# Layer 1 of a two-layer trunk: the MLP's hidden values turned by VectorE and DMA instead of TensorE

**Profile.** One profiled execution on the slowest core, in us unless ns is written; L12 is line 12 of the kernel. 1 busy time (PEld: TensorE's weight loads), 2 busy tenths in 40 slices (PEclk: granted clock), 3 DMA queues, 4 the chain that ended last, 5 costly groups with the idle time before them and its releaser, 6 DMA issues.

```text
span 487.3 us, 7931 instructions; the slowest of 8 cores (486.2 to 487.3 us)
## 1 busy us (share of the span) xinstructions
PE 478.3 (98%) x3284; PEld 439.7 (90%) x3284; DVE 260.5 (53%) x360; ACT 240.3 (49%) x425; POOL 57.2 (12%) x50
## 2 busy tenths in 40 slices
PE   8999999999999999999999999999999999999995
PEld 5999888889998888899999999999999988888884
DVE  3875675891109758854111212111126689978896
ACT  5956478831256766553131111110125579978872
POOL 0034303131000211222000300000000040000000
PEclk9999999999999999999999999999999999999999
DMA  8933412120033113070699999898986699999931
GB/s 206 328 95 94 172 44 87 43 87 1 0 100 118 44 44 128 10 253 2 178 326 341 336 313 336 277 304 285 263 277 180 129 321 342 343 318 322 335 134 43
DMA packets 27683, 92.10 MB, mean 189 GB/s; under 512 B 3712, under 2 KB 5632, under 8 KB 27648
## 3 DMA queue, kind: packets, MB, share of 16 engines
q1 hardware_dynamic: 27360, 91.45, 58.8%
q10 hardware_dynamic: 288, 0.15, 0.1%
HBM read 91.06 MB, written 0.52 MB: 188 GB/s over the span
## 4 chain that ended last, share of the span: by engine, by line
PE 87%; issue 7%; DVE 2%; POOL 2%; ACT 1%; DVEq 0%; POOLq 0%
PE acc L1472 13%; PE acc L1401 13%; PE acc L1232 6%; PE acc L1233 5%; PE acc L1234 5%; PE acc L1212 4%; PE acc L1214 4%; PE acc L1213 4%; PE acc L1273 3%; PE acc L1295 3%; PE acc L1376 3%; PE acc L1496 3%; PE acc L1536 3%; PE acc L1534 3%; PE acc L1535 3%
## 5 line engine op out<-in xcount | busy, mean ns | idle before, releaser
L849 DVE TENSOR_TENSOR w_lob<-w_rawb,w_hib 128x1024 fp32r<-128x1024 f32 x66 | 77.1, 1230 | 4.3 <-ACT w_hib L591 4.3
L591 ACT ACTIVATE w_hib<-w_rawb 128x1024 fp32r<-128x1024 f32 x66 | 64.1, 1047 | 0.0
L1472 PE MATMUL acc<-hidden,w_rawb 128*128 128x143 f32 x512 | 63.1, 285 | 0.0
L1401 PE MATMUL acc<-mlp_in,w_rawb 128*128 128x143 f32 x512 | 63.0, 284 | 0.0
L1472 PEld LDWEIGHTS acc<-hidden,w_rawb 128*128 128x128 f32 x512 | 62.9, 189 | 0.0
L1401 PEld LDWEIGHTS acc<-mlp_in,w_rawb 128*128 128x128 f32 x512 | 62.8, 189 | 0.0
L679 ACT ACTIVATE logit<-acc,neg_decay_cols,key_scale 128x143 f32<-128x143 f32 (+1 forms) x128 | 47.8, 505 | 12.4 <-PE acc L1273 12.4
L1212 PE MATMUL acc<-w_parts_a,x_gain_parts 128*128 128x384 f32 (+1 forms) x128 | 39.7, 310 | 0.0
L1213 PE MATMUL acc<-w_parts_a,x_gain_parts 128*128 128x384 f32 (+1 forms) x128 | 39.5, 308 | 0.0
L1214 PE MATMUL acc<-w_parts_a,x_gain_parts 128*128 128x384 f32 (+1 forms) x128 | 39.5, 308 | 0.0
L1051 DVE TENSOR_TENSOR hidden<-act_sb 128x286 f32<-128x286 f32 x16 | 9.0, 565 | 53.2 <-ACT act_sb L759 53.2
(11 more groups left out here) (204 smaller groups left out, 980.1 us busy)
## 6 DMA issues: line engine op xcount, KB each, us to landing
w_rawb<-in_weights SPq DMA_DIRECT2D x138, 512.0 KB, 11.5
w_rawa<-in_weights SPq DMA_DIRECT2D x19, 512.0 KB, 3.8
x_stage<-in_x_t SPq DMA_DIRECT2D x6, 512.0 KB, 11.2
w_vg_raw<-in_w_vg SPq DMA_DIRECT2D x8, 200.0 KB, 9.2
x_stage<-in_x_t SPq DMA_DIRECT2D x3, 256.0 KB, 7.1
residual<-in_x_own SPq DMA_DIRECT2D x1, 572.0 KB, 4.0
w_rawk<-in_weights SPq DMA_DIRECT2D x1, 512.0 KB, 13.7
w_rawq<-in_weights SPq DMA_DIRECT2D x1, 512.0 KB, 3.6
```

Of the source, the lines that this page charges most:

```text
L591: act.activation(hi[:, :], raw[:, :], ACT.Copy).then_inc(w_hi, 1)
L849: dve.tensor_tensor(lo[:, :], raw[:, :], hi[:, :].bitcast(F32), ALU.subtract).then_inc(w_lo, 1)
L1401: mm = pe.matmul(bank(2 * (i % 3) + half, QN), slot_of(u)[0][:, k * P:(k + 1) * P], h_t[:, k * QN:(k + 1) * QN], start=(k == 0), stop=(k = ...
L1472: mm = pe.matmul(bank(DN0_BANKS[j % 2], QN), slot_of(u)[0][:, kk * P:(kk + 1) * P], hid[:, k * QN:(k + 1) * QN], start=(k == 0), stop=(k = ...
```

**Starting point.**

| | us |
|---|---|
| time, median of 3 runs | 508.06 (490.25 to 514.89) |
| the profiled execution: its own time | 489.14 |
| the profiled execution: span of the slowest core (core 7) | 487.3 |
| TensorE (PE) busy in it | 478.3 (98%) |
| VectorE (DVE) busy | 260.5 (53%) |
| ScalarE (ACT) busy | 240.3 (49%) |
| GpSimd (POOL) busy | 57.2 (12%) |
| moved by DMA | 92.10 MB, 189 GB/s |

**Reference program.**

```python
D_MODEL, D_FF = 1024, 4096

def sq_relu_mlp(h, w1, w2):
    return jnp.square(jax.nn.relu(h @ w1)) @ w2

for i in range(2):
    h = h + mixers[i](rmsnorm(h, norm_mix[i]))      # 0: attention, 1: pooling
    h = h + sq_relu_mlp(rmsnorm(h, norm_mlp[i]), mlp_w1[i], mlp_w2[i])
return rmsnorm(h, final_norm)
```

**Patch.**

`turn` moves from TensorE to VectorE, which transposes each 32 by 32 block of `hid_nat` by itself into one of four buffers. GpSimd's queue then stores the four strips of 32 partitions to a scratch tensor in device memory (runs of 128 elements) and loads them back with the blocks in their places, into one of two buffers `hid_t`. ScalarE and VectorE take the parts from there. The wait for `inv3_step` on TensorE moves to the last down group; ScalarE and VectorE now do part of their splits ahead of `hid1_part`.

```diff
+SQUARE = 32
+QUARTERS = P // SQUARE
+TURNED = 4
+        hid_turned = [at(f"hidden_squares_turned{i}", [P, HALF], F32, LP + 8 * KB + 2 * KB * i) for i in range(TURNED)]
+        hid_t = [at(f"hidden_turned{i}", [P, HALF], F32, off) for i, off in enumerate((LP + 16 * KB, OT + 6 * KB))]
+        hid_dram = [nc.dram_tensor(f"hidden_scratch{c}", (QUARTERS, SQUARE, QUARTERS, GROUP * SQUARE), F32, kind="Internal").ap()
+                    for c in range(GROUPS)]
+        def turned_in(c):
+            return hid_t[c % 2][:, :].rearrange("p (a f j) -> p f a j", a=QUARTERS, f=GROUP)
+        def hid1_parts(c, part):
+            return hid1[c % 3][:, :].rearrange("p (f h a j) -> p f h a j", f=GROUP, h=2, a=QUARTERS)[:, :, part, :, :]
     # GpSimd
+            def hidden_out(c):
+                gp.wait_ge(turned, c + 1)
+                for a in range(QUARTERS):
+                    rows = hid_turned[c % TURNED][a * SQUARE:(a + 1) * SQUARE, :].rearrange("p (q n) -> p q n", q=QUARTERS)
+                    gp.dma_start(hid_dram[c][:, :, a, :].rearrange("q i n -> i q n"), rows).then_inc(hid_out, 16)
+            def hidden_back(c):
+                gp.wait_ge(hid_out, 16 * QUARTERS * (c + 1))
+                if c >= 2:
+                    gp.wait_ge(hid1_lo, c - 1)
+                gp.dma_start(hid_t[c % 2][:, :], hid_dram[c].rearrange("q i a n -> (q i) (a n)")).then_inc(hid_back[c % 2], 16)
+            for c in range(GROUPS):
+                hidden_out(c)
+                hidden_back(c)
     # ScalarE
             def hid1_part(c):
-                act.wait_ge(turned, c + 1)
+                act.wait_ge(hid_back[c % 2], 16 * (c // 2 + 1))
                 if c >= 3:
                     act.wait_ge(dn1_used, GROUP * (c - 2))
-                act.activation(tokens3(hid1[c % 3], 2 * OWN, 0, GROUP, 0, OWN), bank(4 + c % 2).rearrange("p (i n) -> p i n", n=OWN),
-                               ACT.Copy).then_inc(hid1_hi, 1)
+                act.activation(hid1_parts(c, 0), turned_in(c), ACT.Copy).then_inc(hid1_hi, 1)
             for c in range(FIRST_GROUPS, GROUPS):
                 positive(c)
+                split_until(LIMIT["up1", c] - GROUP)
                 hid1_part(c - FIRST_GROUPS)
                 split_until(LIMIT["up1", c])
     # VectorE
+                dve.tensor_tensor(hid1_parts(c, 1), turned_in(c), hid1_parts(c, 0).bitcast(F32), ALU.subtract).then_inc(hid1_lo, 1)
+            def turn(c):
+                dve.wait_ge(sq1, c + 1)
+                if c >= TURNED:
+                    dve.wait_ge(hid_out, 16 * QUARTERS * (c - TURNED + 1))
+                dve.transpose(hid_turned[c % TURNED][:, :].rearrange("p (q f n) -> p f q n", q=QUARTERS, f=GROUP),
+                              hid_nat[c % 3][:, :].rearrange("p (f q n) -> p f q n", q=QUARTERS, f=GROUP)).then_inc(turned, 1)
             split_until(LIMIT["first"])
+            for c in range(FIRST_GROUPS):
+                turn(c)
             ...
             for c in range(FIRST_GROUPS, GROUPS):
+                split_until(LIMIT["up1", c] - GROUP)
                 hid1_part(c - FIRST_GROUPS)
                 split_until(LIMIT["up1", c])
+                turn(c)
     # TensorE
-            def turn(c):
-                ...
-                for i in range(GROUP):
-                    mm = pe.transpose(bank(4 + c % 2)[:, i * P:(i + 1) * P], hid_nat[c % 3][:, i * P:(i + 1) * P], ident[:, :])
-                mm.then_inc(turned, 1)
-                turn(c - FIRST_GROUPS)
                 if c > FIRST_GROUPS:
                     down(c - FIRST_GROUPS - 1)
-            for c in range(GROUPS - FIRST_GROUPS, GROUPS):
-                turn(c)
-                down(c - 1)
-            down(GROUPS - 1)
+            for c in range(GROUPS - FIRST_GROUPS - 1, GROUPS):
+                down(c)
```

More of the change, by code:

```diff
@@ L320, in build @@
         relu1, sq1, turned, hid1_hi, hid1_lo = (sem(n) for n in ("relu1", "relu1_squared", "turned", "hid1_hi", "hid1_lo"))
+        hid_out, hid_back = sem("hidden_out"), [sem(f"hidden_back{i}") for i in range(2)]
         dn_full, y_sum, ss_done, fin_step, fin_rt = (sem(n) for n in ("dn_full", "y_sum", "ss_done", "fin_step", "fin_rt"))
@@ L1102, in hid1_part @@
                 dve.wait_ge(hid1_hi, c + 1)
-                h = hid1[c % 3]
-                dve.tensor_tensor(tokens3(h, 2 * OWN, 0, GROUP, OWN, 2 * OWN), bank(4 + c % 2).rearrange("p (i n) -> p i n", n=OWN),
-                                  tokens3(h, 2 * OWN, 0, GROUP, 0, OWN).bitcast(F32), ALU.subtract).then_inc(hid1_lo, 1)
+                dve.tensor_tensor(hid1_parts(c, 1), turned_in(c), hid1_parts(c, 0).bitcast(F32), ALU.subtract).then_inc(hid1_lo, 1)
[5 more added lines that the diff above has]
+                              hid_nat[c % 3][:, :].rearrange("p (f q n) -> p f q n", q=QUARTERS, f=GROUP)).then_inc(turned, 1)
             split_until(LIMIT["first"])
+            for c in range(FIRST_GROUPS):
+                turn(c)
             split_until(LIMIT["up1", FIRST_GROUPS - 1])
@@ L1519, in down @@
                 if last:
+                    pe.wait_ge(inv3_step, 1)
                     steps = [(i, c0 // HALF, (c0 % HALF, c0 % HALF + c1 - c0)) for c0, c1 in Y_PIECES for i in range(GROUP)]
```

**Effect.** The kernel now needs 3.7% more time.

The changed kernel takes 508.05 us (median of 4 runs, 507.86 to 527.05), against 499.15 us for the kernel before on the same chips (4 runs, 489.11 to 514.89). In some executions of either kernel a die runs at a lower clock throughout; among the others the ratio is 1.0374, with a 95% interval of 1.0344 to 1.0404: about 18 us slower. The profiled execution took 507.86 us; its slowest core, core 1, has a span of 505.9 us.

The account below looks back on a forecast made before the run. It took TensorE as the bound, transfers close behind. Eight serial trips, 408.2 + 8 x 9.8 = 486.6 us, then 1.3, 5.4 and 6.2 us, end at 499.6 us, above 492 by traffic; forecast 500 us, range 488 to 520.

Parts of the forecast that it names:

- What is removed, 2.8 us: On TensorE's path: four transposes per group hold back the next product by 0.35 us, 8 x 0.35 = 2.8 us saved.
- The traffic, 4.7 us: On the DMA engines: 4.2 MB added, 12.7 us of stream with about 8 us to spare, span 487.3 + 4.7 = 492 us.
- The larger of two ends: End of the span: 492 us by the added traffic alone, 499.6 us by the serial chain of trips.
- One trip of 9.8 us: GpSimd's queue: two landings of at least 2.5 us each, 3.1 us of transfer, five issues at 1.7 us together.
- The chain hidden at first and overtaking only in the last four groups: Trips of 9.8 us against TensorE's 10.9 us per group while up and down groups alternate, 5.4 us in the last four.
- From the last load to the end, 12.9 us: Behind the last load at 486.6 us: 1.3 us of parts, 5.4 us of products, the tail of 6.2 us.
- The way to the other side: Small transfers served between weights' packets, trips 8 us or less, chain hidden: 489 to 493 us; within 2% had chance 0.42.

**Why the prediction had the direction right and the size short.**

**The main cause.** The detour through device memory puts eight trips one behind the other, and they set the end. On the slowest core of the changed kernel the chain that ended last runs from the first store at 410.7 us through the trips to the load of group 6, back at 484.0 us, and then through the weight splits that stand behind ScalarE's wait for it. On seven of the eight cores it runs through the trips; on core 0, at a granted clock of 0.81, it runs through TensorE's products after one wait of 11.0 us for group 0. The clock is not the cause: in another execution no core had a mean clock below 0.976, and it took 508.04 us. With all transfers kept but nobody waiting for them the kernel took 498.8 us, so the waits for the trips are worth 9.3 of the 508.05 us. With the transfers left out as well it took 487.9 us, so the traffic, 4.2 MB beside a stream of weights that already fills the DMA engines, is worth 10.9 us when nobody waits for it. The kernel before took 490.0 us.

These two prices add up because they were taken one after the other; it is not shown that they are independent. In the changed kernel ScalarE and VectorE never wait for a raw weight to land in this stage, on any core: what the trace shows of the traffic there is longer trips, 9.6 to 10.7 us from one load to the next beside the full stream and 7.0 to 7.4 us where the stream was thin. With everybody's waits kept, but a quarter of the bytes and two issues per trip in place of five, the kernel took 498.3 us, with a wait of 8.9 us of TensorE at the first down group. How much of these 9.8 us below the changed kernel is due to the bytes and how much to the issues stays open.

**What is removed, 2.8 us: nearly right.** The prediction read 0.35 us for a group's four transposes. Without transposes and without transfers the kernel was 2.1 us faster (0.996, 0.9946 to 0.9974), with a new wait of 1.2 us for group 0's parts at the first down group in that number.

**The traffic, 4.7 us: mis-sized.** The prediction let the stream grow by 12.7 us and counted 8 us to spare: the last weights would land near 480 us and be split by 482.2, with a span of 492 us. With all transfers kept and nobody waiting, the last unit landed at 484.3 us and was split by 487.9, and the span was 497.7 us; the kernel took 8.8 us more than before the change, 10.9 us more than without the transfers. ScalarE waited 13.6 us for raw weights, and the stream, which without the transfers is over by 470 us, still ran at a DMA share of 1.01 up to 480. A likely reason, which no run tests: without the transfers VectorE was busy without a gap from 460 to 475 us, so the splits already lagged behind the landings and little time was to spare.

**The larger of two ends: not refuted, but both ends were short.** The prediction took the larger of 492 us by traffic and 499.6 us by the chain (its terms as printed add up to 499.5). The spans were 497.7 us with the traffic and no waits, and 505.9 us in the changed kernel, whose last chain is the trips. Each is about 6 us longer than forecast.

**One trip of 9.8 us: the interval came out by luck.** A load was issued every 9.3 us and the last landed near 487.9 us (issued at 485.1, landed in 2.8), where the prediction said 486.6. But its 9.8 us was made of two landings of 2.5 us, as of an idle machine, 3.1 us of transfer and 1.7 us of issues. In the trace the five issues took 2.8 us and the wait for the stores' landing 6.6 us on average. The load's landing, another 7.4 us (median), is not in the interval at all, since the next group's stores wait only for the load's issue. Landings taken too short, and one landing counted too many, cancelled out. A group's own trip holds both: 17 us for group 0.

**The chain hidden at first and overtaking only in the last four groups: wrong.** Group 0 was turned at 410.3 us and wanted at 416.7. TensorE waited 12.2 us at the very first down group. With group 0 freed of its trip the wait moved to the next group and the kernel took 510.5 us; with 50 extra products in place of the wait, so that the clock stayed at 1.00 through it, it took 508.8 us. So the chain is behind from the start, and a wait that is taken away early comes back later.

**From the last load to the end, 12.9 us: too short by 5 us.** This step holds most of the missing time. The prediction put behind the last load its parts, one down group and the tail. It was 18 us (487.9 to 505.9), because the weights of the last two down groups are split by ScalarE and VectorE behind their waits for the trips: group 6 could start only 3 us after its own load was back, at 487.0, and two groups (12.8 us on this core, whose clock was 0.81; 48 products at the pace of 1.00 are 10.9 us) and the tail were still to come.

**The way to the other side** asked for trips of 8 us or less, so that only the traffic counts, and a time of 489 to 493 us. Its end was wrong too: even with nobody waiting for the trips the kernel took 498.8 us, 1.8% more than before.

The page "DMA: Bandwidth & Descriptors" of the Trainium skill (Queues, rings and completion order) says that each DMA engine alternates between the queues that have work for it, packet by packet. The traces fit that, though they do not show the alternation itself: a 64 KB store needed 6.8 us while 512 KB units of weights, many outstanding, needed 12.8, and the last load, with the weights' stream over, landed in 2.8 us. The same page's fit for one transfer (Anatomy of one DMA) would be 2.15 us for 64 KB, an estimate; the measured 6.8 us under load decides.

Left open: whether a faster chain alone would gain something. Issuing the next group's stores ahead of the load did not make it faster, as GpSimd then waited 48.7 us for VectorE's turns; the kernel took 508.8 us.

**What to carry to other kernels.**

Where the DMA engines already run at a share of 1.00, a detour through memory can be paid twice, by its traffic (here 10.9 us with nobody waiting) and by the waits for its landings (here another 9.3 us). Measure the traffic alone by keeping the transfers without their waits. When you shrink the transfers instead, keep their number, or bytes and issues change together. Take the landing time from a row under the same load, and compare the full length of the first trip, not the interval between trips, with the time at which its result is first wanted; count a landing into the interval only if something in the chain waits for it. In programs that run in order, see what stands behind a new wait: here it held back the weight splits, and TensorE's waits bore their name.

**What the runs showed of the hardware.**

- Size mattered little for a small transfer beside the stream of weights: a 64 KB load landed in 5.7 us and one of 256 KB in 7.4 us (medians, two kernels), against 2.8 us for 256 KB once the weights were through.
- TensorE's granted clock fell from 1.00 to 0.50, the level of 1.2 GHz, during its 12 us of waiting, and was back at 1.00 between 3 and 6 us after the products started again, depending on the core. On cores 0 and 1 it then went to 0.81, from 440 us to the end of the products at about 500 us, with the other six cores at 1.00 between 445 and 460 us, over the same work, and the products there came every 0.263 us in place of 0.2275.
- The page "TensorE: Matmul & The Clock Gate" of the Trainium skill (Part 1) tells of a peak-current limiter that takes a whole die to 13/16 under dense matmuls on three cores of it. The number agrees with 0.81. The rest does not: here two cores of a die had it and the two others had not, and in the profiled execution of the kernel before all eight cores, with TensorE 98% busy on each, ran at 0.996 or more. The measurement decides.
